# WKV stage: 32x32 blocks reach the solve by VectorE transposes and return by ScalarE copies; the order of loads and work changes

**Profile.** How to read it: one execution, slowest core, us unless ns; L and a number is a source line. 1 busy time by engine, 2 the same in 40 slices (tenths; PEclk the granted TensorE clock), 3 DMA queues, 4 the chain that set the end, 5 groups by cost and what they waited for, 6 DMA issues and landing times. The chain is left out here.

```text
span 1084.9 us, 17432 instructions; the slowest of 8 cores (1063.0 to 1084.9 us)
## 1 busy us (share of the span) xinstructions
PE 831.9 (77%) x7173; PEld 589.7 (54%) x7173; DVE 617.7 (57%) x924; ACT 370.1 (34%) x560; POOL 259.3 (24%) x321
## 2 busy tenths in 40 slices
PE   5859999888688579989850848598588775758996
PEld 2437777763344347766640423464448775327884
DVE  0547888622488864878860388543006343218986
ACT  1054333112342126877760000121221211137774
POOL 0161111001356422353441039300008310000000
PEclk9879999959788889999975869799799896888998
DMA  9522222173854142554427958547441322978980
GB/s 270 195 97 79 80 95 78 39 242 101 232 211 156 63 161 73 175 168 138 131 67 258 278 174 292 178 127 254 165 118 50 90 85 80 339 294 268 330 352 19
DMA packets 86815, 179.17 MB, mean 165 GB/s; under 512 B 35664, under 2 KB 57488, under 8 KB 77776
## 3 DMA queue, kind: packets, MB, share of 16 engines
q1 hardware_dynamic: 85008, 152.89, 44.3%
q10 hardware_dynamic: 1728, 25.17, 6.2%
HBM read 159.92 MB, written 18.12 MB: 164 GB/s over the span
## 5 line engine op out<-in xcount | busy, mean ns | idle before, releaser
L293 PE MATMUL ada_ps<-ada_w,ada_wide 128*128 128x512 f32 x128 | 63.5, 656 | 25.4 <-DMA ada_w<-in_w_ada 25.4
L213 DVE TENSOR_TENSOR ff_w_lo<-fu_raw,ff_w_hi 128x2048 fp32r<-128x2048 f32 x33 | 75.4, 2292 | 11.0 <-ACT ff_w_hi L209 11.0
L136 PE MATMUL cv_ps<-h_hi,cv_w_hi 128*128 128x512 f32 x160 | 65.5, 409 | 13.1 <-POOL h_lo L428 11.8
L209 ACT ACTIVATE ff_w_hi<-fu_raw 128x2048 fp32r<-128x2048 f32 x33 | 63.2, 1917 | 17.1 <-PE ff_pu L2229 11.9
L586 DVE SCALAR_TENSOR_TENSOR cv_acc<-cv_pad,vec,cv_acc 128x512 f32<-128x512 f32 (+1 forms) x96 | 65.7, 684 | 4.0 <-POOL cv_pad L492 1.1
L136 PE MATMUL cv_ps<-h_lo,cv_w_hi 128*128 128x512 f32 x160 | 63.4, 396 | 0.0
L136 PE MATMUL cv_ps<-h_hi,cv_w_lo 128*128 128x512 f32 x160 | 63.2, 395 | 0.0
L136 PE MATMUL rw_pa<-h_hi,rw_w_hi 128*128 128x512 f32 x128 | 53.9, 421 | 8.3 <-DVE rw_w_lo L1387 8.3
L293 PEld LDWEIGHTS ada_ps<-ada_w,ada_wide 128*128 128x128 f32 x128 | 26.7, 213 | 58.7 <-issue 54.6
L1747 PE MATMUL wk_ps<-wk_ab 64*64 64x64 f32 x640 | 16.8, 275 | 51.0 <-DMA wk_ab<-scratch_chan 35.2
L136 PE MATMUL rw_pa<-h_hi,rw_w_lo 128*128 128x512 f32 x128 | 52.3, 408 | 0.0
(11 more groups left out here) (372 smaller groups left out, 2090.5 us busy)
## 6 DMA issues: line engine op xcount, KB each, us to landing
fu_raw<-in_w_gu SPq DMA_DIRECT2D x22, 1024.0 KB, 11.3
ada_w<-in_w_ada SPq DMA_DIRECT2D x8, 2048.0 KB, 14.1
wk_ring<-in_w_m ACTq DMA_DIRECT2D x8, 2048.0 KB, 10.9
rw_w<-in_w_rkv SPq DMA_DIRECT2D x8, 1664.0 KB, 8.0
cv_w_raw<-in_w_xbc SPq DMA_DIRECT2D x24, 512.0 KB, 3.5
fu_raw<-in_w_down SPq DMA_DIRECT2D x11, 1024.0 KB, 10.3
dt_z_w<-in_w_z SPq DMA_DIRECT2D x4, 2048.0 KB, 14.6
wk_ring<-in_w_ada ACTq DMA_DIRECT2D x4, 2048.0 KB, 12.8
```

Source lines behind the costliest of these rows:

```text
L136: last = pe.matmul(out, a[:, k, :], b[:, k, :], start=(k == 0 and n == 0), stop=(k == KD - 1 and n == len(terms) - 1))
L209: act.activation(hi[:, u % self.SLOTS_HI, :], self.raw[:, u % self.SLOTS_RAW, :], ACT.Copy).then_inc(self.high, 1)
L213: dve.tensor_tensor(lo[:, u % self.SLOTS_HI, :], self.raw[:, u % self.SLOTS_RAW, :], hi[:, u % self.SLOTS_HI, :].bitcast(F32), ALU.subtrac ...
L293: last = pe.matmul(self.ps[:, n % self.banks, :], self.wide[:, k, :], wt[:, k, :], start=(k == 0), stop=(k == KD - 1))
```

**Starting point.**

| | before |
|---|---|
| median of 3 runs | 1087.54 us |
| the profiled execution, its own time | 1086.73 us |
| its span on the slowest core (core 4) | 1084.9 us |
| TensorE busy, share of the span | 831.9 us, 77% |
| VectorE busy | 617.7 us, 57% |
| ScalarE busy | 370.1 us, 34% |
| GpSimd busy | 259.3 us, 24% |
| DMA packets, of these under 512 B | 86815, 35664 |
| granted TensorE clock, core 4 | 0.876 of full speed |
| TensorE, VectorE busy from 590 to 910 us | 234.49 us, 139.75 us |

**Task.**

```python
def step(s, inp):
    rt, wt, kt, vt, kkt, at = inp
    sa = jnp.einsum('dbhij,dbhj->dbhi', s, -kkt)
    s = s * wt[..., None, :] + sa[..., None] * (kkt * at)[..., None, :] + vt[..., None] * kt[..., None, :]
    return s, jnp.einsum('dbhij,dbhj->dbhi', s, rt)
```

**Change tried.** The blocks no longer pass through memory. `lay` writes them to the solve's layout with four VectorE transposes of 32 partitions each; after the solve VectorE turns them back, and ScalarE spreads them into `ww`, scaled by 0 or 1 by the parity of the block. The third group is laid out twice over to fill 128 rows. In `SEQ` the first four tiles' NT come ahead of their KT and of the first merge unit; the shares in `SOLVE` are placed anew; the first two merge units are loaded after tiles 1 and 3 have arrived; the loads `load_tok` no longer stand behind block loads in SyncE's queue. The factors that choose the direction of each row (`ways`) are now made by VectorE.

```diff
-    SEQ = pair_of(0) + [("GR", 0)] + pair_of(1) + pair_of(2) + [("GR", 1)] + pair_of(3) + pair_of(4) + [("GM", 0), ("GM", 1), ("PO", 0)]
+    SEQ = [(x, c) for x in ("NT", "KT") for c in FIRST[0:4]] + [("GR", 0)] + pair_of(2) + pair_of(3) + [("GR", 1)] + pair_of(4)
+    SEQ += [("GM", 0), ("GM", 1), ("PO", 0)]
...
-    SOLVE = {("NT", 4): ((0, 0),), ("NT", 5): ((0, 1), (0, 2)), ("NT", 6): ((0, 3),), ("NT", 7): ((0, 4),),
-             ("PO", 0): ((0, 5), (0, 6), (0, 7), (0, 8), (0, 9)), ("Z", 0): ((1, 0), (1, 1)), ("T", 0): ((1, 2),),
-             ("PO", 1): ((1, 3), (1, 4)), ("Z", 2): ((1, 5),), ("T", 2): ((1, 6),), ("AT", 0): ((1, 7), (1, 8), (1, 9))}
+    LAY, BACK = "lay", "back"
     BY_POOL = SOLVE_GROUPS - 1
+    SOLVE = {("KT", 0): ((0, LAY),), ("NT", 8): ((0, 0), (0, 1)), ("NT", 9): ((0, 2),), ("NT", 4): ((BY_POOL, LAY), (0, 3), (0, 4)),
+             ("NT", 5): ((0, 5), (0, 6)), ("NT", 6): ((0, 7),), ("NT", 7): ((0, 8),), ("PO", 0): ((0, 9), (1, LAY), (1, 0)),
+             ("T", 0): ((1, 1),), ("PO", 1): tuple((1, n) for n in range(2, 9)), ("Z", 2): ((1, 9),), ("Z", 4): ((BY_POOL, BACK),)}
...
-            for n, c in enumerate(FIRST):
-                store_blocks(c)
-                if n + A_RING < N_TILES:
-                    load_first(n + A_RING)
-                if n == 3:
-                    load_blocks(0)
-                elif n == 5:
-                    load_blocks(BY_POOL)
-            load_blocks(1)
-            for c in (0, 1):
-                load_tok(c)
-            store_solved(0)
-            for c in (0, 1, 2, 3):
-                load_ww(c)
-            for c in (2, 3):
-                load_tok(c)
-            store_solved(1)
-            for c in (4, 5):
-                load_ww(c)
-                load_tok(c)
-            for c in (6, 7):
-                load_ww(c)
+            for n in range(A_RING, N_TILES):
+                load_first(n)
+            for c in range(N_FAR + 2):
                 load_tok(c)
             for c in (N_FAR, N_FAR + 1):
...
-            load_unit(0)
-            load_unit(1)
+            for t in (0, 1):
+                act.wait_ge(chan_in[2 * t + 1], 16)
+                load_unit(t)
+            act.wait_ge(marked, 2 * 4)
             BEFORE = {("V", 0): (6, 7), ("V", 2): (8, 9)}
+            SPREAD = {("TB", 0): (0, 1), ("R", 0): (2, 3), ("R", 2): (4, 5), ("R", 4): (6, 7), ("R", 6): (8, 9)}
+
+            def spread_out(c):
+                gr = BY_POOL if c >= N_TILES - 2 else c // 4
+                lane_at = PAIRS * (c - first_in(gr))
+                act.wait_ge(solved, gr + 1)
+                if c >= B_RING:
+                    act.wait_ge(dve_done, DVE["TT" if c - B_RING >= N_FAR else "T", c - B_RING])
+                for kind in (PLAIN, TURNED):
+                    src = solved_at(gr)[kind if gr != BY_POOL or c % 2 else 1 - kind][:, lane_at:lane_at + PAIRS, :]
+                    dst = ww[:, c % B_RING, kind, :].rearrange("p (j w) -> p j w", w=WC)
+                    for h in (0, 1):
+                        last = act.activation(dst[:, :, QB * h:QB * h + QB], src, ACT.Copy, scale=parity[:, h:h + 1])
+                last.then_inc(spread, 1)
...
             for key in ACTS:
...
+                for tile in SPREAD.get(key, ()):
+                    spread_out(tile)
...
+            def lay(gr):
+                tiles = slice(first_in(gr), min(first_in(gr) + LANES, N_TILES))
+                n = tiles.stop - tiles.start
+                for c in range(tiles.start, tiles.stop):
+                    dve.wait_ge(dve_done, DVE["NT", c])
+                dst = (u_pool if gr == BY_POOL else u_at(gr)).rearrange("p r e -> p e r")
+                for h in range(4):
+                    rows, cols = slice(QB * h, QB * h + QB), slice(QB * (h % 2), QB * (h % 2) + QB)
+                    src = nt[rows, tiles, :].rearrange("p c (j w) -> p (c j) w", w=WC)[:, :, cols].rearrange("p l e -> p e l")
+                    if n < LANES:
+                        src = src.unsqueeze(2).to_broadcast([QB, QB, LANES // n, PAIRS * n])
+                    last = dve.transpose(out=dst[rows], in_=src)
+                    if h < 3:
+                        then(last)
+                if gr == BY_POOL:
+                    last.then_inc(laid, 1)
+                else:
+                    then(last)
+
+            def turned_back(dst, src):
+                return dve.transpose(out=dst.rearrange("p l e -> p e l"), in_=src)
...
+                if share == LAY:
+                    return lay(gr)
+                if share == BACK:
+                    dve.wait_ge(stepped, 2 * (QB - 1))
+                    dve.wait_ge(solved, BY_POOL)
+                    then(turned_back(v_pool[:, :, :], w_pool.rearrange("p r e -> p e r")))
+                    turned_back(w_[:, :, :], w_pool).then_inc(solved, 1)
...
-                    chosen(u, w, back, forth).then_inc(solved, 1)
-                    chosen(v, w, forth, back).then_inc(solved, 1)
-                    dve.wait_ge(solved, 2 * gr + 2)
-
+                    then(chosen(u, w, back, forth))
+                    then(chosen(v, w, forth, back))
+                    then(turned_back(w, u.rearrange("p r e -> p e r")))
+                    then(turned_back(u, v.rearrange("p r e -> p e r")))
+                    dve.tensor_copy(v, w).then_inc(solved, 1)
+                    dve.wait_ge(solved, gr + 1)
```

More of the change, by code:

```diff
@@ L1508, in phase_wkv @@
     group_of = lambda c: c // 4
-    tiles_in = lambda gr: range(4 * gr, min(4 * gr + 4, N_TILES))
-    rows_in = lambda gr: 4 * PAIRS * len(tiles_in(gr))
+    first_in = lambda gr: 4 * gr
+    LANES = QB // PAIRS
     A_RING, B_RING = 4, 2
@@ L1515, in phase_wkv @@
     chan_in, own_in = [sem(f"wk_chan_in{s}") for s in range(A_RING)], [sem(f"wk_own_in{s}") for s in (0, 1)]
[L1516 to L1519, removed]
+    tok_in = [sem(f"wk_tok_in{s}") for s in range(B_RING)]
+    spread, laid, lanes, chosen_ways = sem("wk_spread"), sem("wk_laid"), sem("wk_lanes"), sem("wk_chosen_ways")
+    state_in, marked = sem("wk_state_in"), sem("wk_marked")
+    mw_in, prepared, stepped = [sem(f"wk_mw_in{s}") for s in (0, 1)], sem("wk_prepared"), sem("wk_stepped")
     pe_done, dve_done, act_done, joined = sem("wk_pe"), sem("wk_dve"), sem("wk_act"), sem("wk_joined")
@@ L1530, in phase_wkv @@
         v_pool, part_pool = sb("v_pool", [P, QB, QB]), sb("part_pool", [P, (QB // 2) ** 2])
-        ways, keep = sb("ways", [P, 2, SOLVE_GROUPS]), sb("keep", [P, 2, FAR_STEPS, PAIRS])
+        flags, lane = sb("flags", [P, 2, SOLVE_GROUPS, LANES]), sb("lane", [P, LANES])
+        parity, ways, keep = sb("parity", [P, 2]), sb("ways", [P, 2, SOLVE_GROUPS]), sb("keep", [P, 2, FAR_STEPS, PAIRS])
         wide = lambda m: m.rearrange("p (n w) -> p n w", w=W)
@@ L1557, in phase_wkv @@
         u_at = lambda gr: u_flat(gr).rearrange("p (i k) -> p i k", k=QB)
+        solved_at = lambda gr: ([v_[:, gr], u_at(gr)] if gr != BY_POOL else [v_pool[:, :, :], w_[:, :, :]])
         tile_pair = lambda u: (u - 1, u + 2) if u in FAR_UNITS else (N_FAR + (u == SLOTS), N_FAR + 2 + (u == SLOTS))
@@ L1599, in load_own @@
                 sp.dma_start(out_slot(c)[:, 3], stored.chan_r[0 if u == 0 else 1, half]).then_inc(own_in[c % 2], 16)
[L1601 to L1643, removed]
@@ L1672, in _ @@
             sp.dma_start(held[0][:, 0::2, :], io["wkv_in"].rearrange("d p f -> p d f")).then_inc(state_in, 16)
-            store_pooled(BY_POOL)
-            for c in (8, 9):
-                load_ww(c)
+            for c in (N_FAR + 2, N_FAR + 3):
                 load_tok(c)
@@ L1685, in _ @@
         def _(pool):
[L1686 to L1698, removed]
+            for h in range(4):
+                for b in (0, 1):
+                    pool.memset(parity[QB * h:QB * h + QB, b:b + 1], 1.0 if h % 2 == b else 0.0).then_inc(marked, 1)
+            n, done = P, 0
+            pool.wait_ge(marked, 2 * 4)
+            v, w = v_pool[:, :, :], w_pool
             pool.memset(w, 0.0).then_inc(prepared, 1)
@@ L1701, in _ @@
             pool.memset(w.rearrange("p i k -> p (i k)")[:, 0:QB * QB:QB + 1], 1.0).then_inc(prepared, 1)
-            pool.wait_ge(u_in[BY_POOL], 16)
-            mid = n // 2
+            pool.wait_ge(laid, 1)
+            pool.wait_ge(chosen_ways, 1)
             pool.wait_ge(prepared, 2)
-            pool.tensor_copy(v_pool[0:mid], u_pool[0:mid]).then_inc(prepared, 1)
+            forth, back = (ways[:, way, BY_POOL:BY_POOL + 1] for way in (PLAIN, TURNED))
+            pool.tensor_scalar(v, u_pool.rearrange("p i k -> p k i"), back, None, ALU.mult).then_inc(prepared, 1)
             pool.wait_ge(prepared, 3)
-            pool.tensor_copy(v_pool[mid:n], u_pool[mid:n].rearrange("p i k -> p k i")).then_inc(prepared, 1)
+            pool.tensor_scalar(u_pool, u_pool, forth, None, ALU.mult).then_inc(prepared, 1)
             pool.wait_ge(prepared, 4)
+            pool.tensor_tensor(v, v, u_pool, ALU.add).then_inc(prepared, 1)
```

(44 more changed lines are left out.)

**Effect.** The edit saved 0.81% of the run time.

The kernel after took 1073.24 us (median of 20 runs, 1068.94 to 1085.99), the one before 1082.62 us (median of 20 runs). The ratio is 0.9919, with a 95% interval of 0.9897 to 0.9941: 0.8% faster, about 8.8 us. The ratio leaves out the slow executions, those in which the cores of one die ran longer at a lower granted clock.

A forecast was written before the change was run, and what follows sets the result against it. It took TensorE in the WKV stage to be bound by a chain through memory and VectorE. Gains of 20, 10 and 5 us less 15 and 4 gave about 16, said as 20 with freed DMA: 1067 us, 1047 to 1085.

The forecast's parts named there:

- Tiles first: Start of the WKV stage: with tile loads first, four tiles arrive some 10 us earlier and TensorE's order gains about 5 us.
- The price of a transpose: VectorE in WKV: read as a 1.95 us swapped pass; 24 us for three layings, 5 us per group for the way back.
- The blocks solved 12.5 us earlier: First WKV solve on VectorE: begins near 597 instead of 625.49 us; first group solved near 662 us instead of 674.5.
- 20 us earlier at the first solved tile: First part of WKV: earlier solve, no 11.68 us wait, no 29.23 us of SyncE block issuing; 20 us gained.
- Later gains of 10 and 5 us: Later WKV: 10 us off the 12.04 us tile-load wait at 776.09, 5 us off its like near 847.
- Exposure of 15 us for the second solve and 4 us for the spreading: WKV losses: second solve's moved shares and transposes expose about 15 us; ScalarE's four copies a tile expose about 4 us.
- The way to end slower: First half of WKV: strided transposes take 4 us or more, VectorE limits, over 30 us added, about 1098 us; slower 0.10.
- The small-row packets: DMA: freed of small packets it gives some further gain, taking the forecast from about 16 us to 20 us.

**Why the prediction was right in direction, and its terms were not.**

The prediction said 1067 us, 20 us faster; measured were 0.8%, about 8.8 us, inside its range. That it lies inside is in part luck: gains forecast too large and losses forecast too large offset each other.

- **What made it faster, and by so little.** The stage gained 7.7 us: 4.1 up to the first V product, less 3.1 up to the first AD unit, and 6.7 from there on. VectorE's first solve began 22.5 us earlier (49.0 to 26.5 us after the first tile load). With the new load order undone alone, that start came 12.4 us later, the stage 13.9 us longer and the kernel was no faster than before (ratio 1.0034). But the blocks were solved only 7.3 us earlier and TensorE's first V came only 4.1 us earlier, since VectorE's stretch from the start of the first solve to its end grew from 48.8 to 64.0 us and its work ahead of a mask held up TensorE's second GR unit by 18.62 us (core 7). Moving a laying and some shares of the solve behind masks, nothing else, brought the second GR unit 15 us forward and took the stage from 319.8 to 315.5 us and the kernel from 1073.24 to 1070.19 us.
- **Tiles first: right.** It said some 10 us earlier for the tiles; the first product came 12.6 us earlier. That TensorE's order would gain about 5 us up to the first merge unit was wrong: that unit began 1.3 us later (22.2 to 23.5). On core 7 it began after a wait of 6.04 us, ended by masks (598.02 us) that VectorE made behind the first laying (589.48 to 598.0). Its weights had landed at 594.5 us, about 20 us after the first tile load, so the masks cost it some 4 us.
- **The price of a transpose: right.** It was read as a swapped pass, 1.95 us for 1,024 elements; measured 2.10 us, whether on 32 or on 128 partitions, 25.2 us for three layings (said 24) and 5.1 us for two turnings back and the copy (said 5).
- **The blocks solved 12.5 us earlier (662 instead of 674.5 us): measured 7.3.** The stretch was well sized: it was to grow by 16 us (a start 28.5 us earlier, an end 12.5 us earlier) and grew by 15.2. The start was not: 22.5 us earlier instead of 28.5. On core 7 the laying (8.51 us), four masks (2.48 us) and the filling of `w` (0.91 us) stand between the masks of the first four strict products and the first solve; the prediction does not say which of them it counted.
- **"20 us earlier at the first solved tile": this is the step that failed.** The blocks were to be solved 12.5 us earlier, and their way back was to give the rest. The wait of 11.68 us between the Z products of the first two tiles and SyncE's 29.23 us of block loads did go. But from the solved blocks to the first V it took 25.0 us where it had taken 21.8, and the first Z came 4.2 us later than before (109.4 to 113.6). TensorE takes its work in a fixed order, and the merge units ahead of Z were themselves late: the first PO unit ended at 110.1 us, 5.6 us later than before, 15 us after the blocks were back in `ww` on the profiled core. The prediction summed VectorE's time and did not ask which masks stood behind it. With the shares of the solve later and the second group's laying moved behind the first pair's Z masks as well, the first V came at 101.5 us, so 18.1 of the 20 us were there (119.6 to 101.5). But then the T masks waited for that work, TensorE waited 15.5 us for them, and the stage took 317.8 us. VectorE had stood idle for 11.7 us between the solved blocks and the first V, so this too was the place of its work, and no run shows its sum to be the bound.
- **Later gains of 10 and 5 us: over-sized.** From the first AD unit to the end 6.7 us were gained; waits for tile loads fell from 8.8 to 2.8 us in the mean of the cores. The wait of 12.04 us, a tile load queued behind block loads, was the longest of any core; the prediction took the slowest core's row for the kernel's. On that core (4) the last part did become 21.0 us shorter (170.9 to 149.9), on core 0 16.3 us, and on the other six between 5.5 us shorter and 2.7 us longer. What the kernel gains is set by the slowest core of each execution, which need not be the same one. With small-row DMAs put back ahead of every tile load, which nothing waited for, 2.4 us of this were lost again; where the rest comes from is not shown by a run of its own.
- **Exposure of 15 us for the second solve and 4 us for the spreading: over-sized by more.** From the first V to the first AD unit the kernel lost 3.1 us. The second solve's steps ran from 693 to 715.6 us beside V, T, X and the PO unit on TensorE (its PO mask came at 723.60, after 8.01 us of idle VectorE); only the last share showed, as a wait of TensorE of 4.77 us for the second pair's Z mask, and 4.7 to 4.8 us on every core:

```profile
735.64 3.68 PE L1691 MATMUL wk_ps<-wk_later,wk_ww 64*64 64x64 f32 x64 [4.77 <-DVE wk_later L1968]
```

- **The way to end slower (transposes of 4 us or more, for about 1098 us): did not come.** They took 2.10 us. The figure does not follow from its own terms either: 35 us of gains less 30 and 4 leave the kernel 1 us faster, about 1086.5 us.

So a term of 20 us that came to 4.1, and 15 that came to 6.7, were set against 19 that came to 3.1: 16 said, 7.7 measured in the stage. The small-row packets, which fell from 35664 to 3536, gave nothing beyond these terms that a run shows, where 4 us were allowed for them. TensorE's new order by itself was not tried.

Two pages of the Trainium skill bear on what VectorE's steps and transposes took. The Trainium skill, page "SBUF — State Buffer", section "SBUF: two separate sides", says that a VectorE instruction with two SBUF inputs and a GpSimd instruction that reads SBUF share one port pair as an exclusive lock, held for a whole instruction. The trace agrees only in part. A VectorE step of 252 elements that takes 0.42 us alone took 2.44 us and ended 0.28 us after GpSimd's two-input pass did (631.12 to 633.61). But during GpSimd's pass with one input (628.05 to 631.03) the VectorE steps of 630.07 and 630.53 took their 0.42 us, so there the lock was not held to the end; spans on GpSimd are rough. VectorE on core 7:

```profile
630.07 0.42 DVE L1921 TENSOR_TENSOR wk_part<-wk_v,wk_w 128x255 f32<-128x255 f32 x1
630.53 0.42 DVE L1923 TENSOR_TENSOR wk_w<-wk_w,wk_part 128x255 f32<-128x255 f32 x1
...
631.45 2.44 DVE L1923 TENSOR_TENSOR wk_w<-wk_w,wk_part 128x252 f32<-128x252 f32 x1
```

and GpSimd on the same core:

```profile
628.05 2.98 POOL L1640 TENSOR_SCALAR wk_kv<-wk_kv,wk_ways 128x1024 f32<-128x1024 f32 x1
631.12 2.49 POOL L1642 TENSOR_TENSOR wk_v_pool<-wk_v_pool,wk_kv 128x1024 f32<-128x1024 f32 x1
```

The Trainium skill, page "Vector Engine (DVE) Microarchitecture Reference", section "The reshape front-end and per-opcode configuration", says a 32x32 transpose sustains one element per cycle per lane. Here 1,024 fp32 elements a lane, read or written with strides, took 2.10 us, 2.05 ns each, against 0.91 us for filling as many; no run here transposed without strides, so whether the strides cost the difference is open.

**What to carry to other kernels.**

Where several engines hand PSUM banks round in a fixed order, ask of every piece of background work which eviction it stands ahead of, and which unit of TensorE needs that bank: moving some of it behind an eviction took 4.3 us off the stage here, beside 7.7 for the whole change, and moving one piece more only made it stand ahead of the next eviction (stage 2.3 us longer again). Before counting a wait as gained, look at what the waiting engine has still to do ahead of it. Parts of a change can be worth little or less than nothing alone and more together: the new load order alone made the stage 3.2 us shorter, the rest alone 6.2 us longer, both together 7.7 us shorter. And a wait read on the slowest core may be that core's alone: look at all of them before it goes into a sum.

**What the runs showed of the hardware.**

- A VectorE transpose of 32x1024 fp32 elements took 2104 ns in the mean, and one of 128x1024 2.01 to 2.10 us: 32 or 128 partitions made no difference that shows.
- ScalarE's copy, scaled by a factor for each partition, of 128x256 elements from SBUF to strided places took 496 ns.
- TensorE's clock after the long wait. The stretches of core 7 after the change (busy us and count of TensorE, its weight loads, VectorE, ScalarE and GpSimd; granted clock; DMA share; GB/s):

```profile
618.00:636.00 18.00, 0.00 (x0) 0.00 (x0) 17.35 (x20) 0.00 (x0) 11.31 (x9) 0.50 0.10 37
636.00:641.00 5.00, 4.55 (x6) 1.97 (x7) 4.79 (x9) 0.00 (x0) 4.30 (x10) 0.50 0.00 0
641.00:646.00 5.00, 5.00 (x12) 1.93 (x10) 4.73 (x9) 0.00 (x0) 4.45 (x8) 0.93 0.00 0
```

  The granted clock was 0.50 (the level of 1.2 GHz) while TensorE waited and in the first 5 us of the GR unit behind the wait, and 0.93 in the next 5 (mostly 2.4 GHz). That unit's 16 products took 9.74 us; the 32 of the next two units, with no long wait ahead, took 15.44. The wait cost 2 us beyond its length.
